# A transformer block on eight cores: head logits side by side, masks in a row, and one low part of the output weights moved behind the mixed rows

## The chip, the cores and the metric

The kernel runs on the 8 cores of one Trainium2 chip, one program for all. Each core computes 128 of the 1024 rows of the output and loads all weights itself. The metric is the device time of one execution in microseconds, that of the slowest core.

## The reference, cut to what matters

One layer of width 1024 over 1024 tokens. A projection of the normalised input feeds two mixers, their outputs are joined and projected, and a feed-forward part follows:

```python
h = rmsnorm(x, norm_mix_pre); proj = h @ w_in
gla_out = gla_mixer(...)          # 4 heads, chunked gated linear attention
dsa_out = dsa_mixer(...)          # 4 heads of 128, shared keys and values
mixed = concatenate([gla_out, dsa_out]) @ w_out
x = x + rmsnorm(mixed, norm_mix_post)
ff = square(relu(rmsnorm(x, norm_ffn_pre) @ w_ff1)) @ w_ff2
x = x + rmsnorm(ff, norm_ffn_post)
```

In `dsa_mixer` an indexer picks 256 keys for each query, and the heads take a softmax over those keys alone: `logits = q @ k * 128**-0.5`, masked, `softmax`, `p @ v`. In `gla_mixer` the output of a head is an attention inside the chunk plus a product of the decayed query with the state of all earlier tokens, normalised per head and multiplied with `silu(r)`.

## The kernel before, in words

Each core owns the last 128 rows of its rolled tokens. Products that need accuracy are made of three matmuls over a high and a low part of both factors (helper `three`, lines 368 to 370): `_hi` is the value rounded by ScalarE's copy (helper `high`, line 817), `_lo` is the rest, a subtraction on VectorE (helper `low`, line 1255) or on GpSimd (line 1110). Weights come in chunks of 128x2048 floats (1 MB), each through a raw buffer, whose next load SyncE issues only when the low part of the chunk before it in that buffer is done (`free` and `load`, line 307), and all in one written order. For the chunk WO3, the last quarter of the output weights, that next load is F2_0b; behind it in SyncE's queue stand F1_2a, F1_2b, F2_1a and F2_1b.

Every engine has its instructions in an order written out by hand, and waits for the others by counting semaphores. Nothing is reordered. The change touches the stage between the last projections and the output projection, once per core, in this order:

- TensorE (PE): `logits(0)`, `logits(1)` (each head six matmuls of 512 columns into a pair of PSUM banks, 4 and 5 or 6 and 7, by turns), `turning`: eight transposes of `own_gla` (line 642), `state(0)` (16 recorded matmuls, line 629), `logits(2)`, `logits(3)`, the chunk attention (lines 653 and 656), `state(1)`. A third head's logits need bank 4 and 5 back, so they wait for the mask of head 0 (`masked`). Then `turn_probs(0)` to `(2)` transpose the normalised probabilities (line 679) after all four are normalised (`p_norm`); the mixer's output of the chunk follows (lines 691 and 695, `o_ready`), then for each of eight key tiles `kt` three matmuls with the values and the turn of tile `kt + 3`. Before tile 4 it turns `o_gla` (line 707, waits for `o_done`). Then `mix(0)` to `mix(3)` multiply the mixed rows with WO0 to WO3.
- VectorE (DVE): `mask_logits(h)` adds the mask in PSUM's place and takes the maximum (lines 1431 and 1433), `normalise(h)` multiplies by the inverse sum (lines 1437 and 1438), `probs_low(kt)` makes the low part of turned probabilities (line 1451), line 1462 makes `o_gla` from `g_ms` and `r_val`, `mix_low` the low part of the mixed rows (line 1468). `low("WO3")` stands between `probs_low(2)` and `probs_low(3)`. After the second `mix_low` come the low parts of F1_0a, F1_0b, F1_1a and F1_1b, then the weighted output (line 1489), `rstd_diag` (line 1492), on which TensorE's turn of the new rows waits (line 729), and the new rows (line 1495).
- ScalarE (ACT): the logarithm for `silu`, `v_hi` (the high part of the values, line 975), `softmax_exp(0)` (line 979), five copies out of PSUM after the turning (lines 989 and 993), `softmax_exp(1)` to `(3)`, the copies of the chunk attention (`attn_evac`), then `probs_high`, WO3's high part, and the squares of the chunk's output (`o_sq`).
- GpSimd (POOL), in this order: WO0 and WO1 low (line 1110), `r_neg` (line 1211), `r_val` times the norm weight (line 1213), `v_lo` (line 1217, waits for `v_hi_done` and the fourth `masked`), the causal cut of `attn_m` (line 1220, waits for `attn_evac`), `r_val` times `r_neg` (line 1223), WO2 low, then `g_ms` in two small instructions (lines 1226 and 1227, `o_rstd`), for which line 1462 waits.

Of the kernel before, what the change touches and what calls it, by code (L numbers as in the profile page):

```python
# [27 lines left out]
P = 128  # L28
# [10 lines left out]
DSA_HEADS, DSA_DIM = 4, 128  # L39
# [77 lines left out]
def block_program(nc, t_in, out):  # L117
    base = ExitStack()
    with base:
# [3 lines left out]
        def region(name, words, *groups):  # L123

            made = []
            for group in groups:
                with ExitStack() as stack:
                    made += [sb_in(stack)(*g) for g in group]
            base.enter_context(nc.sbuf_tensor(name, [P, words], F32))
            return made  # L130
# [67 lines left out]
        raw_x, cap, scores, _, ik_c, ik_sq, v_hi, v_lo = region(  # L198
            "score_hold", 2 * S, [("raw_x", [P, CHUNK_ELEMS])], [("cap_sb", [P, S]), ("scores", [P, S])],
            [("gap_cap", [P, S]), ("ik_c", [P, NB, IDX_DIM]), ("ik_sq", [P, NB, IDX_DIM])],  # L200
            [("v_hi", [P, NB, DSA_DIM], F32R), ("v_lo", [P, NB, DSA_DIM], F32R)])
# [163 lines left out]
        def _(pe):  # L365
# [248 lines left out]
            def logits(h):  # L614
                if h >= 2:
                    pe.wait_ge(q["masked"], h - 1)
                for hh in range(2):
                    cols = slice(hh * HALF, (hh + 1) * HALF)
                    m = three(ps[:, 4 + 2 * (h % 2) + hh, :], q_hi[:, h, :], q_lo[:, h, :], key_hi[:, cols], key_lo[:, cols],
                              True, True)  # L620
                m.then_inc(q["logit_ready"], 1)
# [19 lines left out]
            for i in range(8):  # L641
                m = pe.transpose(ps[:, 1 + i // 4, (i % 4) * P:(i % 4 + 1) * P], own_gla[:, i // 2, (i % 2) * P:(i % 2 + 1) * P],
                                 ident)
                if i % 4 == 3:
                    m.then_inc(q["gla_t_ready"], 1)
            pe.wait_ge(q["r_done"], 1)
            state(0)
            logits(2)
            logits(3)

            pe.wait_ge(q["gla_t_evac"], 2)
            for t in range(2):
# [144 lines left out]
        def _(act):  # L797
# [173 lines left out]
            act.activation(r_neg[:], r_val[:], ACT.Relu, scale=-1.0)  # L971
            link(act.activation(r_log[:], r_log[:], ACT.Exp, scale=-1.0))
            act.activation(r_log[:], r_log[:], ACT.Ln, bias=1.0).then_inc(q["silu_log"], 1)
            act.wait_ge(q["key_roped"], 2)
            act.copy(v_hi[:], kv_n[:, :, P:256]).then_inc(q["v_hi_done"], 1)

            def softmax_exp(h):
                act.wait_ge(q["masked"], h + 1)
                act.activation(prob[:, h, :], prob[:, h, :], ACT.Exp, bias=p_bias[:, h:h + 1], scale=DSA_DIM ** -0.5,
                               accum_out=p_sum[:, h:h + 1]).then_inc(q["exp_done"], 1)  # L980

            softmax_exp(0)

            act.wait_ge(q["own_zero"], 1)
            act.wait_ge(q["gla_t_ready"], 1)
# [5 lines left out]
            m.then_inc(q["gla_t_evac"], 1)  # L991
            act.wait_ge(q["gla_t_ready"], 2)
            act.copy(gla_k_t[:], ps[:, 2, :].rearrange("p (t i) -> p t i", t=4)).then_inc(q["gla_t_evac"], 1)
            softmax_exp(1)
            softmax_exp(2)
            softmax_exp(3)
            act.wait_ge(q["silu_sum"], 1)
            act.activation(r_neg[:], r_neg[:], ACT.Exp, scale=-1.0).then_inc(q["silu_exp"], 1)
            act.wait_ge(q["attn_ready"], 1)
# [243 lines left out]
        def _(dve):  # L1243
            seq = [0]

            def link(ins):

                seq[0] += 1
                ins.then_inc(q["v_chain"], 1)
                dve.wait_ge(q["v_chain"], seq[0])  # L1250

            def low(n):
                dve.wait_ge(q["w_hi"], INDEX[n] + 1)
                hi, lo = split_of(n)
                dve.tensor_tensor(lo, raw_of(n), hi.bitcast(F32), ALU.subtract).then_inc(q["low_v"], 1)  # L1255
# [118 lines left out]
            for j in range(2 * IDX_HEADS):  # L1374
                hh, h = j // IDX_HEADS, j % IDX_HEADS
# [52 lines left out]
            def mask_logits(h):  # L1428
                dve.wait_ge(q["logit_ready"], h + 1)
                bank = 4 + 2 * (h % 2)  # L1430
                link(dve.tensor_tensor_reduce(prob[:, h, :], ps[:, bank:bank + 2, :].rearrange("p a b -> p (a b)"), scores[:],  # L1431
                                              1.0, LOWEST, ALU.add, ALU.max, p_max[:, h:h + 1]))
                dve.tensor_scalar(p_bias[:, h:h + 1], p_max[:, h:h + 1], -(DSA_DIM ** -0.5), None, ALU.mult).then_inc(q["masked"], 1)
# [3 lines left out]
                link(dve.reciprocal(p_inv[:, h:h + 1], p_sum[:, h:h + 1]))  # L1437
                dve.tensor_scalar(prob[:, h, :], prob[:, h, :], p_inv[:, h:h + 1], None, ALU.mult).then_inc(q["p_norm"], 1)

            mask_logits(0)  # L1440
            mask_logits(1)
            normalise(0)
            mask_logits(2)
            mask_logits(3)
            normalise(1)
            normalise(2)
            normalise(3)
# [5 lines left out]

            for kt in range(3):
                probs_low(kt)
            low("WO3")
            probs_low(3)
            dve.wait_ge(q["o_rstd"], 1)
            dve.wait_ge(q["silu_done"], 1)
# [6 lines left out]
            def mix_low(i, bank):  # L1466
                dve.wait_ge(q["mix_hi_done"], i + 1)
                dve.tensor_tensor(mix_lo[:, 4 * i:4 * i + 4, :], ps[:, bank, :].rearrange("p (k n) -> p k n", k=4),
                                  mix_hi[:, 4 * i:4 * i + 4, :].bitcast(F32), ALU.subtract).then_inc(q["mix_lo_done"], 1)
# [4 lines left out]
            probs_low(6)  # L1474
            probs_low(7)
            mix_low(1, 6)
            ff_low = [n for n in CHUNKS[FF_FIRST:] if LOW_ON[n] == "V"]

            def low_upto(last):
# [139 lines left out]
```

## Time and profile before

| | us |
|---|---|
| median of 3 runs | 292.09 |
| lowest and highest run | 291.55 and 308.92 |
| the profiled execution, its own time | 291.44 |
| span of its slowest core (core 5) | 289.6 |
| spans of the eight cores | 286.5 to 289.6 |
| PE busy | 259.4 (90%) |
| DVE, ACT, POOL busy | 229.8 (79%), 177.4 (61%), 106.1 (37%) |

The span runs from the first to the last instruction of a core. The profiled execution's own time is 1.8 us more than the span of its slowest core. All rows below are of core 5; their times count from its span's start. "Busy" of an instruction includes what it waits for after it has been dispatched, so a duration can hold a hidden wait.

### The profile page before, as it was taken

Reading aid. Unit: us, or ns where it says so; the run is one execution under the profiler, and the core shown is the slowest. Engines: PE = TensorE matmul, PEld = TensorE weight load, DVE = VectorE, ACT = ScalarE, POOL = GpSimd, SP = SyncE. Lnnn points to the kernel's source line nnn. Section 1 sums busy time; section 2 is a strip of 40 time slices with the busy share of each in tenths; the row PEclk is TensorE's granted clock in tenths of the full one; section 3 lists DMA queues with packets and bytes.
Section 4 is the critical chain, followed back from the end, with each engine's and each line's share of the span. In section 5 each row is a group of like instructions: output and inputs, shape, how many; then the busy total and the mean of one; then the engine's idle time right before and its main releaser. Section 6 shows DMA issues by size and latency. Waiting matters only on the chain.

```text
span 289.6 us, 3770 instructions; the slowest of 8 cores (286.5 to 289.6 us)
## 1 busy us (share of the span) xinstructions
PE 259.4 (90%) x1452; PEld 220.2 (76%) x1452; DVE 229.8 (79%) x299; ACT 177.4 (61%) x220; POOL 106.1 (37%) x79
## 2 busy tenths in 40 slices
PE   0379996989999989999999879999999999999991
PEld 0258996979799969986488757888888888888870
DVE  0479959797999999999878686993999788787632
ACT  2788336376844614114679747695988688878700
POOL 0000035322978999699996950033000000000001
PEclk9989999899999999999999999999999999999997
DMA  6994982040074333679667456647499999999201
GB/s 156 306 321 142 318 311 110 1 145 3 0 254 183 146 143 149 193 263 305 256 210 295 148 195 242 251 184 251 167 336 327 301 327 343 354 329 363 95 0 74
DMA packets 10218, 61.54 MB, mean 212 GB/s; under 512 B 1636, under 2 KB 2008, under 8 KB 3416
## 3 DMA queue, kind: packets, MB, share of 16 engines
q1 hardware_dynamic: 10200, 61.30, 61.3%
q8 instruction: 11, 0.18, 0.2%
q14 instruction: 7, 0.06, 0.1%
HBM read 60.77 MB, written 0.52 MB: 212 GB/s over the span
## 4 chain that ended last, share of the span: by engine, by line
PE 57%; POOL 14%; DMA 9%; DVE 8%; ACT 6%; issue 4%; SPq 0%; DVEq 0%; POOLq 0%; ACTq 0%
PE ps L368 16%; PE ps L369 16%; PE ps L370 16%; POOL ring_lo L1110 7%; DMA raw<-in_IQ 6%; PE ps L390 5%; DMA raw<-in_XT 3%; ACT ring_hi L817 2%; DVE ring_lo L1255 2%; PE ps L629 1%; PE ps L757 1%; POOL v_lo L1217 1%; DVE prob L1431 1%; DVE more_lo L1255 1%; POOL ak L1162 1%
## 5 line engine op out<-in xcount | busy, mean ns | idle before, releaser
L817 ACT CAST ring_hi<-raw 128x2048 fp32r<-128x2048 f32 (+1 forms) x32 | 59.6, 1884 | 12.5 <-DMA raw<-in_U 4.6
L1255 DVE TENSOR_TENSOR ring_lo<-raw,ring_hi 128x2048 fp32r<-128x2048 f32 (+1 forms) x23 | 52.4, 2297 | 18.0 <-ACT ring_hi L817 17.9
L368 PE MATMUL ps<-ring_hi,xt_hi 128*128 128x256 f32 (+1 forms) x152 | 45.4, 298 | 4.5 <-DVE gate L1330 2.5
L369 PE MATMUL ps<-ring_lo,xt_hi 128*128 128x256 f32 (+1 forms) x152 | 44.8, 295 | 0.0
L370 PE MATMUL ps<-ring_hi,xt_lo 128*128 128x256 f32 (+1 forms) x152 | 44.6, 294 | 0.0
L1110 POOL TENSOR_TENSOR ring_lo<-raw,ring_hi 128x2048 fp32r<-128x2048 f32 x9 | 42.7, 4755 | 0.5 <-ACT ring_hi L817 0.5
L1231 POOL TENSOR_SCALAR stat<-stat 128x1 f32<-128x1 f32 x3 | 2.4, 804 | 107.7 <-ACT sq_junk L1093 85.8
L1396 DVE TENSOR_SCALAR_CACHE_REDUCE junk<-scores,key 128x1024 bf16<-128x1024 f32 x32 | 40.9, 1280 | 1.1
L368 PEld LDWEIGHTS ps<-ring_hi,xt_hi 128*128 128x128 f32 x152 | 30.0, 197 | 5.8 <-DVE gate L1330 2.7
L1255 DVE TENSOR_TENSOR more_lo<-raw,more_hi 128x2048 fp32r<-128x2048 f32 x12 | 27.2, 2290 | 7.1 <-ACT more_hi L817 7.1
L369 PEld LDWEIGHTS ps<-ring_lo,xt_hi 128*128 128x128 f32 x152 | 30.0, 198 | 0.6
L370 PEld LDWEIGHTS ps<-ring_hi,xt_lo 128*128 128x128 f32 x152 | 30.0, 198 | 0.3
L817 ACT CAST more_hi<-raw 128x2048 fp32r<-128x2048 f32 x12 | 22.7, 1913 | 2.3 <-DMA raw<-in_F_5b 2.0
L421 PE MATMUL ps<-xt_hi,ring_hi 128*116 128x512 f32 x16 | 8.1, 507 | 13.9 <-ACT xt_hi L820 13.9
L368 PE MATMUL ps<-ak_hi,ring_hi 128*128 128x256 f32 x56 | 16.0, 286 | 0.4 <-POOL ak_lo L1164 0.4
L1131 POOL TENSOR_TENSOR rstd<-mean_sq,half_neg 128x8 f32<-128x8 f32 x1 | 1.7, 1655 | 40.0 <-DVE mean_sq L1299 40.0
L368 PE MATMUL ps<-ring_hi,x1t_hi 128*128 128x512 f32 x40 | 16.1, 401 | 0.0
L369 PE MATMUL ps<-ak_lo,ring_hi 128*128 128x256 f32 x56 | 15.8, 283 | 0.0
L370 PE MATMUL ps<-ak_hi,ring_lo 128*128 128x256 f32 x56 | 15.8, 283 | 0.0
L368 PE MATMUL ps<-ring_hi,ht_hi 128*128 128x512 f32 x40 | 15.7, 392 | 0.0
L370 PE MATMUL ps<-ring_hi,x1t_lo 128*128 128x512 f32 x40 | 15.6, 391 | 0.0
L370 PE MATMUL ps<-ring_hi,ht_lo 128*128 128x512 f32 x40 | 15.6, 390 | 0.0
(272 smaller groups left out, 658.5 us busy)
## 6 DMA issues: line engine op xcount, KB each, us to landing
raw<-in_WO SPq DMA_DIRECT2D x4, 1024.0 KB, 4.9
raw<-in_XT SPq DMA_DIRECT2D x3, 1024.0 KB, 7.9
raw<-in_XN SPq DMA_DIRECT2D x3, 1024.0 KB, 4.8
raw<-in_DQ SPq DMA_DIRECT2D x2, 1024.0 KB, 6.4
w_gr<-in_GR SPq DMA_DIRECT2D x2, 1024.0 KB, 8.5
w_gv<-in_GV SPq DMA_DIRECT2D x2, 1024.0 KB, 7.9
raw<-in_F_0a SPq DMA_DIRECT2D x2, 1024.0 KB, 9.2
raw<-in_F_0b SPq DMA_DIRECT2D x2, 1024.0 KB, 6.8
```

What stands on the lines that cost most here:

```text
L368: pe.matmul(out_ap, a_hi, b_hi, start=first, stop=False, skip_group_check=shared)
L369: pe.matmul(out_ap, a_hi, b_lo, start=False, stop=False, skip_group_check=shared)
L370: return pe.matmul(out_ap, a_lo, b_hi, start=False, stop=last, skip_group_check=shared)
L390: m = pe.matmul(ps[:, bank, :], own_t[:, k, :], w[:, i, :], start=(k == 0), stop=(k == KT - 1))
L421: pe.matmul(ps[0:U0_N, hh, :], u_hi[:, k, :], xt_hi[:, k, cols], start=(k == 0), stop=False)
L629: m = pe.matmul(ps[:, 3, cols], at[:, t, rows], v[:, cols], start=(t == 0 and pair == 0), stop=(t == KT - 1 and pair == 1), skip_group_che ...
L757: m = pe.transpose(ps[:, 6 + g % 2, i * P:(i + 1) * P], relu_h[:, g % 2, i * P:(i + 1) * P], ident)
L817: act.copy(split_of(n)[0], raw_of(n)).then_inc(q["w_hi"], 1)
L1110: pool.tensor_tensor(lo, raw_of(n), hi.bitcast(F32), ALU.subtract).then_inc(q["low_g"], 1)
L1162: pool.tensor_tensor(ak[:], ak[:], decay[:, p, :], ALU.mult).then_inc(q["a_weighted"], 1)
L1255: dve.tensor_tensor(lo, raw_of(n), hi.bitcast(F32), ALU.subtract).then_inc(q["low_v"], 1)
L1396: link(dve.tensor_scalar(junk[:], scores[:], thr, None, ALU.is_ge, ALU.add, accum_out=count[:]))
```

## The change

On TensorE `state(0)` and its wait for `r_done` move behind `logits(2)` and `logits(3)`, which now follow the turning. On VectorE the four `mask_logits` stand in a row ahead of the four `normalise`, and `low("WO3")` moves from behind `probs_low(2)` to behind the second `mix_low`. On ScalarE `softmax_exp(1)` follows `softmax_exp(0)` ahead of the five copies, and `v_hi` moves behind `softmax_exp(3)`. No instruction is added or removed; GpSimd's and SyncE's programs stay as they are.

```diff
--- before.py
+++ after.py
@@ -643,10 +643,10 @@
                                  ident)
                 if i % 4 == 3:
                     m.then_inc(q["gla_t_ready"], 1)
+            logits(2)
+            logits(3)
             pe.wait_ge(q["r_done"], 1)
             state(0)
-            logits(2)
-            logits(3)
 
             pe.wait_ge(q["gla_t_evac"], 2)
             for t in range(2):
@@ -971,8 +971,6 @@
             act.activation(r_neg[:], r_val[:], ACT.Relu, scale=-1.0)
             link(act.activation(r_log[:], r_log[:], ACT.Exp, scale=-1.0))
             act.activation(r_log[:], r_log[:], ACT.Ln, bias=1.0).then_inc(q["silu_log"], 1)
-            act.wait_ge(q["key_roped"], 2)
-            act.copy(v_hi[:], kv_n[:, :, P:256]).then_inc(q["v_hi_done"], 1)
 
             def softmax_exp(h):
                 act.wait_ge(q["masked"], h + 1)
@@ -980,6 +978,7 @@
                                accum_out=p_sum[:, h:h + 1]).then_inc(q["exp_done"], 1)
 
             softmax_exp(0)
+            softmax_exp(1)
 
             act.wait_ge(q["own_zero"], 1)
             act.wait_ge(q["gla_t_ready"], 1)
@@ -991,9 +990,10 @@
             m.then_inc(q["gla_t_evac"], 1)
             act.wait_ge(q["gla_t_ready"], 2)
             act.copy(gla_k_t[:], ps[:, 2, :].rearrange("p (t i) -> p t i", t=4)).then_inc(q["gla_t_evac"], 1)
-            softmax_exp(1)
             softmax_exp(2)
             softmax_exp(3)
+            act.wait_ge(q["key_roped"], 2)
+            act.copy(v_hi[:], kv_n[:, :, P:256]).then_inc(q["v_hi_done"], 1)
             act.wait_ge(q["silu_sum"], 1)
             act.activation(r_neg[:], r_neg[:], ACT.Exp, scale=-1.0).then_inc(q["silu_exp"], 1)
             act.wait_ge(q["attn_ready"], 1)
@@ -1437,11 +1437,9 @@
                 link(dve.reciprocal(p_inv[:, h:h + 1], p_sum[:, h:h + 1]))
                 dve.tensor_scalar(prob[:, h, :], prob[:, h, :], p_inv[:, h:h + 1], None, ALU.mult).then_inc(q["p_norm"], 1)
 
-            mask_logits(0)
-            mask_logits(1)
+            for h in range(DSA_HEADS):
+                mask_logits(h)
             normalise(0)
-            mask_logits(2)
-            mask_logits(3)
             normalise(1)
             normalise(2)
             normalise(3)
@@ -1453,7 +1451,6 @@
 
             for kt in range(3):
                 probs_low(kt)
-            low("WO3")
             probs_low(3)
             dve.wait_ge(q["o_rstd"], 1)
             dve.wait_ge(q["silu_done"], 1)
@@ -1474,6 +1471,7 @@
             probs_low(6)
             probs_low(7)
             mix_low(1, 6)
+            low("WO3")
             ff_low = [n for n in CHUNKS[FF_FIRST:] if LOW_ON[n] == "V"]
 
             def low_upto(last):
```

TensorE, from the end of `logits(1)` (first row) to `state(1)`, before:

```order
L370 MATMUL ps<-key_hi,q_lo 128x512
L642 MATMUL ps<-tab,own_gla 128x128 x8
L629 MATMUL ps<-w_gv,at 128x256 x8
L368 MATMUL ps<-key_hi,q_hi 128x512
...
L370 MATMUL ps<-key_hi,q_lo 128x512
L653 MATMUL ps<-qdec_bd,gla_k_t 128x256 x2
L656 MATMUL ps<-qdec_bd,gla_k_t 64x128 x2
L629 MATMUL ps<-w_gv,at 128x256 x8
```

and the same place now:

```order
L370 MATMUL ps<-key_hi,q_lo 128x512
L642 MATMUL ps<-tab,own_gla 128x128 x8
L368 MATMUL ps<-key_hi,q_hi 128x512
...
L370 MATMUL ps<-key_hi,q_lo 128x512
L629 MATMUL ps<-w_gv,at 128x256 x8
L653 MATMUL ps<-qdec_bd,gla_k_t 128x256 x2
L656 MATMUL ps<-qdec_bd,gla_k_t 64x128 x2
L629 MATMUL ps<-w_gv,at 128x256 x8
```

The first L629 row (`state(0)`) has moved behind the twelve matmuls of the two heads; all from L653 on stands where it stood.

VectorE, from the first turned probabilities to the feed-forward chunks (`ring_lo<-raw` is WO3, `more_lo` F1_0a and F1_0b, `raw_own` and `raw_at` F1_1a and F1_1b), before:

```order
L1451 TENSOR_TENSOR prob_lo<-ps,prob_hi 128x512 x3
L1255 TENSOR_TENSOR ring_lo<-raw,ring_hi 128x2048
L1451 TENSOR_TENSOR prob_lo<-ps,prob_hi 128x512
L1462 SCALAR_TENSOR_TENSOR o_gla<-ps,g_ms,r_val 128x128 x4
L1451 TENSOR_TENSOR prob_lo<-ps,prob_hi 128x512 x2
L1468 TENSOR_TENSOR mix_lo<-ps,mix_hi 128x512
L1451 TENSOR_TENSOR prob_lo<-ps,prob_hi 128x512 x2
L1468 TENSOR_TENSOR mix_lo<-ps,mix_hi 128x512
L1255 TENSOR_TENSOR more_lo<-raw,more_hi 128x2048 x2
L1255 TENSOR_TENSOR ring_lo<-raw_own,ring_hi 128x2048
L1255 TENSOR_TENSOR ring_lo<-raw_at,ring_hi 128x2048
```

and now:

```order
L1449 TENSOR_TENSOR prob_lo<-ps,prob_hi 128x512 x4
L1459 SCALAR_TENSOR_TENSOR o_gla<-ps,g_ms,r_val 128x128 x4
L1449 TENSOR_TENSOR prob_lo<-ps,prob_hi 128x512 x2
L1465 TENSOR_TENSOR mix_lo<-ps,mix_hi 128x512
L1449 TENSOR_TENSOR prob_lo<-ps,prob_hi 128x512 x2
L1465 TENSOR_TENSOR mix_lo<-ps,mix_hi 128x512
L1255 TENSOR_TENSOR ring_lo<-raw,ring_hi 128x2048
L1255 TENSOR_TENSOR more_lo<-raw,more_hi 128x2048 x2
L1255 TENSOR_TENSOR ring_lo<-raw_own,ring_hi 128x2048
L1255 TENSOR_TENSOR ring_lo<-raw_at,ring_hi 128x2048
```

WO3's low part has left the place ahead of the fourth `prob_lo` and stands ahead of the four feed-forward chunks.

ScalarE, from the last step of the logarithm to the exponential of `r_neg`, the difference:

```order
 L973 ACTIVATE r_log<-r_log 128x512
-L975 CAST v_hi<-kv_n 128x1024
-L979 ACTIVATE prob,p_sum<-prob,p_bias 128x1024
-L989 COPY qdec_bd<-ps 64x2x128 x2
-L989 COPY qfull_bd<-ps 64x2x128 x2
-L993 COPY gla_k_t<-ps 128x512
-L979 ACTIVATE prob,p_sum<-prob,p_bias 128x1024 x3
+L977 ACTIVATE prob,p_sum<-prob,p_bias 128x1024 x2
+L988 COPY qdec_bd<-ps 64x2x128 x2
+L988 COPY qfull_bd<-ps 64x2x128 x2
+L992 COPY gla_k_t<-ps 128x512
+L977 ACTIVATE prob,p_sum<-prob,p_bias 128x1024 x2
+L996 CAST v_hi<-kv_n 128x1024
```

`v_hi` has moved from the first place to the last, and a second exponential ahead of the copies.

## Rows read from the trace of the kernel before

**Rows 1.** The page, part 4: chain of work that ended last, by line.

```profile
PE ps L368 16%; PE ps L369 16%; PE ps L370 16%; POOL ring_lo L1110 7%; DMA raw<-in_IQ 6%; PE ps L390 5%; DMA raw<-in_XT 3%; ACT ring_hi L817 2%; DVE ring_lo L1255 2%; PE ps L629 1%; PE ps L757 1%; POOL v_lo L1217 1%; DVE prob L1431 1%; DVE more_lo L1255 1%; POOL ak L1162 1%
```

**Rows 2.** Timeline of PE: start us, us, operation, count, [idle before, releaser].

```profile
157.04 3.72 PE L629 MATMUL ps<-w_gv,at 128*128 128x256 f32 x16
161.95 1.50 PE L679 MATMUL ps<-tab,prob 128*128 128x128 f32 x12 [1.18 <-DVE prob L1438]
...
170.28 0.50 PE L368 MATMUL ps<-prob_hi,v_hi 128*128 128x512 f32 x1 [1.62 <-DVE prob_lo L1451]
...
172.00 0.66 PE L707 MATMUL ps<-tab,o_gla 128*128 128x128 f32 x4 [0.32 <-DVE o_gla L1462]
```

**Rows 3.** Timeline of POOL, the same columns.

```profile
152.00 1.28 POOL L1211 TENSOR_TENSOR r_neg<-r_neg,r_log 128x512 f32<-128x512 f32 x1
...
157.30 2.91 POOL L1217 TENSOR_TENSOR v_lo<-kv_n,v_hi 128x1024 fp32r<-128x1024 f32 x1 [2.31 <-DVE p_bias L1433]
...
161.23 1.70 POOL L1223 TENSOR_TENSOR r_val<-r_val,r_neg 128x512 f32<-128x512 f32 x1
162.89 4.58 POOL L1110 TENSOR_TENSOR ring_lo<-raw,ring_hi 128x2048 fp32r<-128x2048 f32 x1
...
167.56 2.12 POOL L1226 TENSOR_SCALAR g_ms<-g_ms 128x4 f32<-128x4 f32 x1
169.76 1.02 POOL L1227 TENSOR_TENSOR g_ms<-g_ms,half_neg 128x4 f32<-128x4 f32 x1
```

**Rows 4.** Timeline of DVE, the same columns.

```profile
154.31 1.23 DVE L1431 CUSTOM_DVE_ANT_0 prob<-ps,scores 128x1024 f32<-128x1024 f32 x1 [0.47 <-PE ps L370]
...
158.09 2.66 DVE L1438 TENSOR_SCALAR prob<-prob,p_inv 128x1024 f32<-128x1024 f32 x1
...
160.86 0.94 DVE L1438 TENSOR_SCALAR prob<-prob,p_inv 128x1024 f32<-128x1024 f32 x1
...
166.01 3.61 DVE L1255 TENSOR_TENSOR ring_lo<-raw,ring_hi 128x2048 fp32r<-128x2048 f32 x1 [0.89 <-ACT ring_hi L817]
...
170.82 1.13 DVE L1462 SCALAR_TENSOR_TENSOR o_gla<-ps,g_ms,r_val 128x128 f32<-128x128 f32 x4 [0.59 <-POOL g_ms L1227]
...
177.03 0.69 DVE L1468 TENSOR_TENSOR mix_lo<-ps,mix_hi 128x512 fp32r<-128x512 f32 x1 [1.68 <-ACT mix_hi L1027]
...
178.84 4.50 DVE L1255 TENSOR_TENSOR more_lo<-raw,more_hi 128x2048 fp32r<-128x2048 f32 x2 [1.12 <-ACT more_hi L817]
...
187.66 1.28 DVE L1489 TENSOR_TENSOR relu_h<-ps,w_post 128x512 f32<-128x512 f32 x2
189.17 0.28 DVE L1492 TENSOR_SCALAR rstd_diag<-tab,stat 128x128 f32<-128x128 f32 x1 [0.23 <-POOL stat L1232]
```

**Rows 5.** Two lines of POOL by source: duration ns min/median/max, first and last start.

```profile
L1110 POOL TENSOR_TENSOR ring_lo<-raw_gate,ring_hi x1: 2386/2386/2386, 126.0 to 126.0; 128x1024 fp32r<-128x1024 f32 x1
L1231 POOL TENSOR_SCALAR stat<-stat x3: 300/310/1802, 188.1 to 283.9; 128x1 f32<-128x1 f32 x3
```

**Rows 6.** Timeline of ACT.

```profile
150.09 1.03 ACT L975 CAST v_hi<-kv_n 128x1024 fp32r<-128x1024 f32 x1
151.03 1.15 ACT L979 ACTIVATE prob<-prob,p_bias 128x1024 f32<-128x1024 f32 x1
...
154.18 1.16 ACT L979 ACTIVATE prob<-prob,p_bias 128x1024 f32<-128x1024 f32 x1
```

**Rows 7.** Timelines of SyncE and ACT: the issue of F2_0b, and its high part.

```profile
169.65 0.33 SPq L307 DMA_DIRECT2D raw<-in_F_0b  x1
...
193.38 1.97 ACT L817 CAST ring_hi<-raw 128x2048 fp32r<-128x2048 f32 x1
```

**Rows 8.** Windows: length, busy us of each engine, PEclk, DMA share, GB/s.

```profile
192.00:196.00 4.00, 4.00 (x19) 3.32 (x18) 3.96 (x7) 3.35 (x5) 2.29 (x2) 1.00 0.03 12
204.00:208.00 4.00, 4.00 (x19) 3.34 (x18) 3.62 (x3) 3.97 (x5) 0.00 (x0) 1.00 0.12 29
208.00:220.00 12.00, 12.00 (x58) 9.90 (x57) 11.48 (x7) 10.46 (x8) 0.00 (x0) 1.00 1.01 345
```

## The prediction

> **What bounds the kernel now.** I read the page's chain first, then the timelines of the four engines around the change, and last the DMA windows. The chain lies mostly on TensorE's matmuls, but POOL's L1110 holds 7% of it and L1217 one more [rows 1]; these come from the stage that is changed. TensorE's timeline there shows three stops: 1.18 us before the first turned probabilities, at 161.95, put down to VectorE's last normalisation; 1.62 us before 170.28, put down to `prob_lo`; and 0.32 us before `o_gla` is turned at 172.00 [rows 2]. Together they are 3.12 us, and they are all that TensorE can gain in this stage while its work stays the same.
>
> The third stop looks small, but it says who holds the end: `o_gla` starts on VectorE at 170.82 after a wait of 0.59 for `g_ms`, and POOL's row runs without a gap from `v_lo` at 157.30 to the end of `g_ms` at 170.78 [rows 3, 4]. Had the first two stops been away, TensorE would have stood in front of `o_gla` instead. So the gain is decided on POOL, and I go through POOL's rows one by one.
>
> **POOL's durations hold hidden waits.** Four times an operation on one of the two engines VectorE and POOL is long just as the other works, and its end fits if it had only begun when the other ended:
> - `g_ms` (line 1226), 128x4 elements, takes 2.12 us from 167.56 to 169.68 [rows 3]; WO3's low part on VectorE ends at 169.62 [rows 4]. The like operation of line 1231 on 128x1 takes 0.30 us at its shortest, and 0.31 in the median [rows 5].
> - That low part takes 3.61 us from 166.01 [rows 4], where two of the same shape take 4.50 (2.25 each) [rows 4]; WO2's low part on POOL ends at 167.47 [rows 3], and 167.47 + 2.2 is 169.7.
> - A normalisation of 158.09 takes 2.66 us and another 0.94 [rows 4]; `v_lo` ends at 160.21 [rows 3].
> - `r_val` times `r_neg` takes 1.70 us [rows 3], with a normalisation until 161.80 beside it [rows 4]; the same shape took 1.28 at 152.00 [rows 3]. `v_lo` itself is 2.91, where 128x1024 took 2.39 at 126.0 [rows 3, 5].
>
> The subtractions out of PSUM that stand beside WO2's low part I count as harmless, since WO2's 4.58 us is no longer than twice the 2.39 of half its shape [rows 3, 5]. The Trainium skill (GPSIMD Engine Reference, Key points) says that POOL shares its SBUF interfaces with VectorE and contends with VectorE instructions in a two-port mode or with two SBUF inputs. WO3's low part has two SBUF inputs, so by that rule nearly all of `g_ms`'s 2.12 us is waiting; the rows agree, but no run here shows `g_ms` alone. If instead the 2.12 us were its own work, the result would be that of the third rival below.
>
> **The change part by part.**
>
> *Logits ahead of `state(0)`, masks in a row.* `state(0)` has sixteen matmuls like `state(1)`, which takes 3.72 us [rows 2]; it no longer stands ahead of the third head's logits. The third mask, which waited for TensorE until 154.31 [rows 4], can start near 151, the fourth near 152.3. The order of the six matmul groups in all is the same amount of work, so TensorE still comes to the end of `state(1)` at 160.77 (161.95 less the stop of 1.18). The four exponentials then set the normalisations. ScalarE: without `v_hi` the first one starts at 150.09; one exponential and the copies took from 151.03 to 154.18, 3.15 us; each other exponential is 1.15 [rows 6]. So the fourth starts at 150.09 + 3.15 + 2 x 1.15 = 155.54 and ends near 156.8, and the last normalisation ends near 157.8. That is 3 us ahead of 160.77: the 1.18 stop goes. If it stayed whole, the sum would still be held by POOL, so its value for the end is between 0 and 1.18, and I take 0 by itself.
>
> *`v_hi` behind the exponentials.* It starts at 155.54 + 1.15 = 156.69 and ends with its 1.03 us [rows 6] at 157.72. POOL's `v_lo` waited before for the fourth mask and started at 157.30; now it waits for `v_hi` and starts at 157.72 + 0.18 = 157.90, the 0.18 being what lay between mask and start before. That costs 0.60. Behind it stand on POOL the causal cut, `r_val`, WO2's low part and `g_ms`, so the price is paid in full on POOL. Against it, no normalisation is left beside `v_lo` or `r_val`: `v_lo` between 2.39 and 2.91, I take 2.39, gain 0.52; `r_val` between 1.28 and 1.70, I take 1.28, gain 0.42. Both lower values are rows of the same shape.
>
> *WO3's low part away from `g_ms`.* `g_ms` between 0.32 and 2.12; I take 0.32 because the like operation is that short and because the long one ends with WO3's. Gain 1.80. The second TensorE stop (1.62) goes with it, as the fourth `prob_lo` no longer stands behind 3.61 us of WO3; by TensorE's own row it can be at the fourth value tile's end 1.18 + 1.62 = 2.80 us earlier, and at `o_gla` 3.12 earlier if `o_gla` is there.
>
> *Sum at `o_gla`.* -0.60 + 0.52 + 0.42 + 1.80 = 2.14 us earlier, less than TensorE's 3.12. So TensorE turns `o_gla` at 172.00 - 2.14 = 169.86, after a stop of about 1 us. From there to the second `mix_low` the order is unchanged, and it comes 2.14 us earlier too: 174.89 in place of 177.03 [rows 4].
>
> *WO3's low part behind the mixed rows.* This is where part is paid back. Before, VectorE stood idle 1.12 us until ScalarE's high part of F1_0a was there at 178.84 [rows 4]. Now 2.2 us of WO3 stand in that place. From the start of `mix_low` it is 0.62 + 2.2 = 2.82 us to F1_0a's low part, where it was 178.84 - 177.03 = 1.81; that is +1.01. The four low parts then run without a gap into line 1489 at 187.66 [rows 4], so they carry it on. Behind that `rstd_diag` waited 0.23 us for POOL [rows 4], of which about 0.19 can be absorbed, as POOL's result comes the full 2.14 earlier. Net there: 2.14 - 1.01 + 0.19 = 1.32 us earlier. TensorE's turn of the new rows waits for just this. WO3's product is the last of four in the mix, with 36 matmuls of 512 columns ahead of it, so it does not wait.
>
> *The loads behind it.* SyncE issues F2_0b at 169.65 when WO3's low part is done [rows 7]; now that is at 174.89 + 0.62 + 2.2 = 177.7, and F1_2a, issued before at 172.69 behind it, follows at once. F2_0b is wanted at 193.38 [rows 7]; 15 us remain for it. The DMA is empty (share 0.03) at 192 to 196 and again (0.12) at 204 to 208, and only then stays full, 1.01 [rows 8]. Five chunks issued from 177.7 to about 185, at the 345 GB/s of the full stretch 3.04 us each, have landed by 177.7 + 5 x 3.04 = 192.9 at the rate alone, near 195 with the way to landing. I cost it at nothing; cover is the empty stretch at 204. From x1 on everything then shifts by 1.32: the full DMA stretch starts after an empty one, so it moves with the work.
>
> *Total.* 291.44 - 1.32 = 290.12 in the profiled execution's own terms. That execution lies 0.65 under the median of the runs shown and close to their lowest (291.55); two of three runs and the profile average 291.7, so a median would be 0.2 to 0.3 higher than my sum. I give 290.3.
>
> **The rivals.**
> - *TensorE holds it.* If POOL is faster than I think (the causal cut and WO2's low part too, or `v_hi` earlier), the gain at `o_gla` is the whole 3.12. Then 3.12 - 0.82 = 2.30 and 289.1 + 0.2 = 289.3. For it: TensorE's stops are all named. Against: POOL would need 1 us more than the sum, and WO2's 4.58 has nothing beside it that would go.
> - *Nothing is left of it.* The 1.18 and 1.62 us are gained on TensorE and stood out again before `o_gla`, and VectorE's four low parts start as before. For it: VectorE had only 1.12 us of idle before them. It needs a POOL gain of 0.8, for example `g_ms` at 1.4. Time 291.6.
> - *Slower: WO3 ahead of the four low parts costs more than POOL gives.* Place: VectorE between the second `mix_low` and line 1489. Price +0.82. It decides from the point where POOL's gain is under 0.82. With `g_ms` at 2.12 as its own work the gain is 0.34 and the time 291.44 + 0.48 + 0.2 = 292.1; with `v_lo` and `r_val` long as well POOL is 0.60 late, the net is +1.42 and the time 293.1. Against it: the ends that fit to 0.1 us.
> - *The late loads come out.* If the five chunks push into the stretch from 204 on, ScalarE waits for a chunk in the feed-forward part; one chunk late is up to 3.04 us, which gives 290.3 + 3.0 = 293.3 at most. Against: two empty stretches.
>
> **How the numbers follow.** Forecast 0.63; TensorE holds it 0.12; nothing left 0.12; slower by WO3's place 0.09; late loads 0.04. The range goes from 289.0 (the first rival with the scatter of runs) to 292.3, which takes in "nothing left" and the near end of the third rival. A difference of 2%, 5.8 us, is about what a measurement of this kernel can tell from no change. All cases lie inside it: the largest gain is 3.12 us, the largest loss about 3. So faster 0.01, same 0.98, slower 0.01.
>
> **What would show it right or wrong.** Line 1226 on POOL near 0.3 us; `v_lo` starting near 157.9, released by ScalarE, with about 2.4 us; no stop before the first turned probabilities; a stop of about 1 us before `o_gla` is turned, near 169.9; WO3's low part at about 2.3 us just ahead of the feed-forward chunks, with no idle between; `rstd_diag` near 187.8 with no wait for POOL. Times here count as in the profile before, if the stages ahead are alike. The prediction is wrong if line 1226 stays long, if TensorE waits in the feed-forward part for a chunk's low part, or if `rstd_diag` starts later than the 189.17 of before.

## The result, and the profile after

| | before | changed |
|---|---|---|
| median of 22 runs each, us | 300.92 | 306.99 |
| lowest and highest | 291.55 to 309.39 | 288.72 to 307.72 |
| median of the undisturbed runs | 292.16 | 289.87 |
| ratio of undisturbed runs, 95% interval | | 0.9914 [0.9889, 0.9939] |
| the profiled execution, us | 291.44 | 289.77 |
| span of its slowest core | 289.6 (core 5) | 287.9 (core 3) |

In 13 of the 22 runs of the changed kernel one or two pairs of neighbouring cores (0 and 1, 2 and 3, and so on) had a lower granted TensorE clock than the rest (0.89 against 0.99) and took about 305 us where the others took 284 to 290, and 11 of the 22 runs of the kernel before are about as long, so the plain medians count that and not the change. By the ratio of the others the changed kernel takes 0.9% less, 2.5 us of 292; the interval (1.8 to 3.2 us) leaves out zero and is far inside 2%.

The two profiles have different slowest cores, which start their stages at different times. I therefore measure from one instruction, VectorE's last step of the mask ahead of the logits, to `rstd_diag`, on the same core. I call this distance the marker. Before, on core 5, it starts here (start us, us, operation):

```profile
143.80 3.81 DVE L1425 TENSOR_TENSOR scores<-scores,cap_sb 128x1024 f32<-128x1024 f32 x1
```

and the marker is 189.17 - 143.80 = 45.37 us [rows 4]; seven of the eight cores have 45.37 to 45.40. VectorE of the changed kernel, core 3:

```profile
142.64 3.81 DVE L1425 TENSOR_TENSOR scores<-scores,cap_sb 128x1024 f32<-128x1024 f32 x1
...
149.69 1.22 DVE L1431 CUSTOM_DVE_ANT_0 prob<-ps,scores 128x1024 f32<-128x1024 f32 x1 [0.46 <-PE ps L370]
...
155.80 0.75 DVE L1438 TENSOR_SCALAR prob<-prob,p_inv 128x1024 f32<-128x1024 f32 x1
...
166.81 1.13 DVE L1459 SCALAR_TENSOR_TENSOR o_gla<-ps,g_ms,r_val 128x128 f32<-128x128 f32 x4 [1.09 <-POOL g_ms L1227]
...
173.02 0.69 DVE L1465 TENSOR_TENSOR mix_lo<-ps,mix_hi 128x512 fp32r<-128x512 f32 x1 [1.69 <-ACT mix_hi L1027]
173.63 2.28 DVE L1255 TENSOR_TENSOR ring_lo<-raw,ring_hi 128x2048 fp32r<-128x2048 f32 x1
175.83 4.49 DVE L1255 TENSOR_TENSOR more_lo<-raw,more_hi 128x2048 fp32r<-128x2048 f32 x2
...
184.63 1.28 DVE L1487 TENSOR_TENSOR relu_h<-ps,w_post 128x512 f32<-128x512 f32 x2
185.95 0.29 DVE L1490 TENSOR_SCALAR rstd_diag<-tab,stat 128x128 f32<-128x128 f32 x1
```

The marker is now 185.95 - 142.64 = 43.31, and 43.28 to 43.33 on all eight cores: 2.07 us less. Each row answers to one of [rows 4]. The third mask starts 7.05 us behind the first row in place of 10.51, the last normalisation is short (0.75) and done long before TensorE wants it. WO3's low part takes 2.28 in place of 3.61 and stands in the gap ahead of the feed-forward chunks, where the idle time of 1.12 has gone. `rstd_diag` waits for nobody.

POOL of the same core, to be set against [rows 3]:

```profile
156.63 2.36 POOL L1217 TENSOR_TENSOR v_lo<-kv_n,v_hi 128x1024 fp32r<-128x1024 f32 x1 [3.23 <-ACT v_hi L996]
158.94 0.64 POOL L1220 TENSOR_SCALAR_AFFINE_SELECT attn_m<-attn_m 128x512 f32<-128x512 f32 x1
159.56 1.28 POOL L1223 TENSOR_TENSOR r_val<-r_val,r_neg 128x512 f32<-128x512 f32 x1
160.80 4.59 POOL L1110 TENSOR_TENSOR ring_lo<-raw,ring_hi 128x2048 fp32r<-128x2048 f32 x1
165.47 0.19 POOL L1226 TENSOR_SCALAR g_ms<-g_ms 128x4 f32<-128x4 f32 x1
165.75 1.03 POOL L1227 TENSOR_TENSOR g_ms<-g_ms,half_neg 128x4 f32<-128x4 f32 x1
```

The causal cut was in the kernel before (core 5):

```profile
160.15 1.10 POOL L1220 TENSOR_SCALAR_AFFINE_SELECT attn_m<-attn_m 128x512 f32<-128x512 f32 x1
```

The same six instructions, and four have become shorter: `v_lo` 2.91 to 2.36, the causal cut 1.10 to 0.64, `r_val` 1.70 to 1.28, `g_ms` 2.12 to 0.19. WO2's 4.59 has not. TensorE, with [rows 2]:

```profile
159.43 1.47 PE L679 MATMUL ps<-tab,prob 128*128 128x128 f32 x12
...
167.99 0.66 PE L707 MATMUL ps<-tab,o_gla 128*128 128x128 f32 x4 [0.74 <-DVE o_gla L1459]
...
186.29 2.05 PE L729 MATMUL ps<-rstd_diag,relu_h 128*128 128x128 f32 x16 [1.22 <-DVE rstd_diag L1490]
```

The stops of 1.18 and 1.62 us are gone, the one before `o_gla` has grown from 0.32 to 0.74, and `o_gla` is turned 25.35 us behind the first row of VectorE, before 28.20: 2.85 us earlier. The last row is where part goes back: TensorE now waits 1.22 us for `rstd_diag`. Before, this row was:

```profile
189.51 2.05 PE L729 MATMUL ps<-rstd_diag,relu_h 128*128 128x128 f32 x16 [0.47 <-DVE rstd_diag L1492]
```

From `rstd_diag` to the last squares (line 1093) all cores but two of the kernel before took 91.3 to 91.4 us; in this execution five of the eight still do, but cores 1, 7 and 3 take 92.2, 91.9 and 92.9. The profiled execution gains only 1.67 us, but not because of this alone: core 5, which loses nothing there, has the same span as core 3, 287.9, as it comes to the mask step 0.37 us later than before (144.17 in place of 143.80). Core 3 comes there early, at 142.64, and loses that lead behind `rstd_diag`. Its TensorE waits, from 190 us on (us in total, times, longest):

```profile
PE ps L368 <- DVE ht_lo L1503: 1.5, 2, 1.0
```

and the chain that ended last, in order of time (start us, us, what), runs over transfers there, which the chain of the kernel before does not from 190 us on:

```profile
228.94 1.93 ACT more_hi L817
230.89 2.31 DVE more_lo L1255
233.21 14.94 DMA raw<-in_F_5a
248.17 1.92 ACT more_hi L817
250.11 2.30 DVE more_lo L1255
252.43 15.29 DMA raw<-in_F_7a
...
272.73 2.29 DVE more_lo L1255
275.02 0.61 DVE ht_lo L1503
```

### The profile page after: what moved, and what is told of

It is laid out like the page before. It is cut to its first block, busy times and chain, and to the rows that moved or that the text cites. A ratio compares the mean times of both kernels' runs of the same rounds, so it can differ in the third digit from the quotient of the medians.

```text
span 287.9 us, 3770 instructions; the slowest of 8 cores (284.3 to 287.9 us)
## 1 busy us (share of the span) xinstructions
PE 259.0 (90%) x1452; PEld 219.2 (76%) x1452; DVE 226.2 (79%) x299; ACT 176.4 (61%) x220; POOL 103.2 (36%) x79
## 4 chain that ended last, share of the span: by engine, by line
PE 33%; DMA 20%; DVE 17%; POOL 12%; ACT 11%; issue 5%; SPq 0%; DVEq 0%; POOLq 0%; ACTq 0%
PE ps L368 9%; PE ps L370 9%; PE ps L369 9%; POOL ring_lo L1110 7%; DMA raw<-in_IQ 6%; DMA raw<-in_F_7a 5%; DMA raw<-in_F_5a 5%; DVE more_lo L1255 4%; PE ps L390 4%; DVE ring_lo L1255 3%; DMA raw<-in_XT 3%; ACT ring_hi L817 2%; ACT more_hi L817 2%; ACT prob L977 1%; DVE scores L1425 1%
## 5 line engine op out<-in xcount | busy, mean ns | idle before, releaser
L1255 DVE TENSOR_TENSOR ring_lo<-raw,ring_hi 128x2048 fp32r<-128x2048 f32 (+1 forms) x23 | 51.1, 2238 | 17.7 <-ACT ring_hi L817 17.6
L368 PE MATMUL ps<-ring_hi,xt_hi 128*128 128x256 f32 (+1 forms) x152 | 45.1, 297 | 2.6 <-POOL ring_lo L1110 1.4
L370 PE MATMUL ps<-ring_hi,xt_lo 128*128 128x256 f32 (+1 forms) x152 | 44.6, 293 | 0.0
L369 PE MATMUL ps<-ring_lo,xt_hi 128*128 128x256 f32 (+1 forms) x152 | 44.5, 293 | 0.0
L421 PE MATMUL ps<-xt_hi,ring_hi 128*116 128x512 f32 x16 | 7.5, 471 | 14.4 <-ACT xt_hi L820 14.4
L421 PEld LDWEIGHTS ps<-xt_hi,ring_hi 128*116 128x116 f32 x16 | 3.3, 208 | 16.2 <-issue 12.6
```

What stands on the lines that cost most here:

```text
L368: pe.matmul(out_ap, a_hi, b_hi, start=first, stop=False, skip_group_check=shared)
L369: pe.matmul(out_ap, a_hi, b_lo, start=False, stop=False, skip_group_check=shared)
L370: return pe.matmul(out_ap, a_lo, b_hi, start=False, stop=last, skip_group_check=shared)
L421: pe.matmul(ps[0:U0_N, hh, :], u_hi[:, k, :], xt_hi[:, k, cols], start=(k == 0), stop=False)
```

## The experiments

Seven further kernels ran, four of them more than once, and so did the kernel before and the changed kernel. The chips differed: on some, TensorE's clock was granted at about 0.92 on all cores. Where that reaches the stage in question, a marker can't be set against 45.37, and I say so.

**One part undone: WO3's low part back between the third and fourth `prob_lo`.**

```diff
             for kt in range(3):
                 probs_low(kt)
+            low("WO3")
             probs_low(3)
...
             mix_low(1, 6)
-            low("WO3")
```

> The change with one part undone: VectorE's low part of WO3 is back between the third and the fourth prob_lo. Marker: from the start of the last mask step ahead of the logits (VectorE, line 1425) to the start of rstd_diag on the same core; it is 45.37 us before and 43.30 changed. Theory (WO3's low part on VectorE and POOL's work take turns on the way to SBUF): WO3's low part takes over 3 us again, g_ms on POOL (line 1226) takes about 2 us instead of 0.19, o_gla comes about 2.0 us later than in the changed kernel, and since WO3 no longer stands ahead of the feed-forward low parts the marker is 44.5, 0.9 under before. Rival (g_ms was long for another reason, WO3's place only queues the fourth prob_lo): line 1226 stays near 0.2 and the marker is near 42.5.

**One part alone: in the kernel before, only that low part moved.**

```diff
-            low("WO3")
             probs_low(3)
...
             mix_low(1, 6)
+            low("WO3")
```

> The kernel before with one part of the change: only WO3's low part moved behind the second mix_low. Theory: g_ms falls from 2.12 to about 0.2 us, the stop of 1.62 us before the fourth value tile goes, the stop of 1.18 before the turned probabilities stays, o_gla comes 1.9 us earlier, 1.0 is paid back at the feed-forward low parts and 0.19 absorbed: marker 44.3 against 45.37 before, 43.30 changed. Rival (WO3's move gives nothing alone because the first stop holds TensorE): marker 45.4 or more.

Both ran on a chip with the clock at 0.92; ratios 0.9914 [0.988, 0.9949] and 0.9936 [0.9909, 0.9963]. In the first `g_ms` took 1.3 to 2.1 us again, in the second 0.19 on all cores, but the markers (45.3 to 46.0 and 45.2 to 46.6) are lengthened by the clock. A repeat of each fell on such a chip too:

> The changed kernel with WO3's low part back between the third and the fourth prob_lo, once more, since in the run before this one TensorE's granted clock lay at 0.92 of full speed on all cores and the marker could not be compared. Where the clock is granted in full from 140 to 190 us: theory (SBUF turns between VectorE and POOL) g_ms near 2 us and the marker (start of the last mask step to start of rstd_diag) 44.5; rival marker 42.5.

> The kernel before with only WO3's low part moved, once more at full clock. Theory: g_ms 0.19 us, the stop of 1.18 us stays, marker 44.3. Rival (nothing alone): 45.4.

There `g_ms` took 1.3 to 2.1 us in the first and 0.19 in the second, and the markers are 45.2 to 45.6 and 44.9 to 46.6. Both kernels then ran beside the kernel before and the changed kernel on one chip.

> The kernel before, unchanged, as the yardstick on the chip of the three runs beside it. Marker (start of the last mask step to start of rstd_diag) 45.4 if the clock is granted in full, more if not.

> The changed kernel, unchanged, on the same chip: marker 2.07 us under the kernel before (as on the first chip), v_lo started by v_hi, g_ms 0.19 us.

> The kernel before with only WO3's low part moved. Theory: marker 1.1 under the kernel before on this chip (1.92 from g_ms, less 1.0 on VectorE, plus 0.19 absorbed). Rival (nothing alone): 0.

> The changed kernel with WO3's low part back. Theory: marker 0.9 under the kernel before on this chip, g_ms near 2 us again. Rival (the rest of the change needs WO3's move to gain at all): 0.

As a yardstick the first two failed: TensorE's clock was 0.87 to 0.93 on their cores in this stretch, unevenly, and the markers are 47.5 to 48.8 and 44.2 to 46.1. (`g_ms` took 2.12 us on all eight cores of the first and 0.19 or 0.20 on all of the second.) But core 0 of the other two was granted 1.00 for most of it. WO3's move alone, core 0, POOL and then VectorE:

```profile
154.44 2.90 POOL L1217 TENSOR_TENSOR v_lo<-kv_n,v_hi 128x1024 fp32r<-128x1024 f32 x1 [2.30 <-DVE p_bias L1433]
...
164.71 0.19 POOL L1226 TENSOR_SCALAR g_ms<-g_ms 128x4 f32<-128x4 f32 x1
```

```profile
140.94 3.80 DVE L1425 TENSOR_TENSOR scores<-scores,cap_sb 128x1024 f32<-128x1024 f32 x1
...
175.05 4.49 DVE L1255 TENSOR_TENSOR more_lo<-raw,more_hi 128x2048 fp32r<-128x2048 f32 x2
...
185.18 0.29 DVE L1492 TENSOR_SCALAR rstd_diag<-tab,stat 128x128 f32<-128x128 f32 x1
```

`v_lo` starts 13.50 us behind the first row, exactly as before, and is as long; only `g_ms` has changed. `o_gla` is turned 1.92 us earlier, and the marker is 44.24: theory 44.3. The part alone is worth 1.13 us. (The clock was down to 0.81 over its last 3 us, but from F1_0a's low part to `rstd_diag` it is 10.13 us, as in the changed kernel, 10.12.) WO3 back, core 0, POOL and VectorE:

```profile
164.98 2.12 POOL L1226 TENSOR_SCALAR g_ms<-g_ms 128x4 f32<-128x4 f32 x1
```

```profile
142.13 3.83 DVE L1425 TENSOR_TENSOR scores<-scores,cap_sb 128x1024 f32<-128x1024 f32 x1
...
163.01 4.03 DVE L1255 TENSOR_TENSOR ring_lo<-raw,ring_hi 128x2048 fp32r<-128x2048 f32 x1 [0.90 <-ACT ring_hi L817]
...
176.24 4.49 DVE L1255 TENSOR_TENSOR more_lo<-raw,more_hi 128x2048 fp32r<-128x2048 f32 x2 [1.11 <-ACT more_hi L817]
```

WO3 ends at 167.04 and `g_ms` at 167.10, as in the kernel before. The clock falls to 0.81 only from about 182 us on, so I compare at F1_0a's low part: it starts 34.11 us behind the first row, before 35.04, 0.93 less. At the same point the changed kernel has 33.19 (1.85 less) and WO3's move alone 34.11 (0.93 less). The two parts add up: 0.93 + 0.93 = 1.86. The rival of either (nothing without the other) falls, and so does the first run's rival, since `g_ms` is long again as soon as WO3's low part stands beside it.

**Logits and masks alone.** The kernel before with the two TensorE and VectorE reorderings, but `v_hi`, the exponentials and WO3 as before.

```diff
-            pe.wait_ge(q["r_done"], 1)
-            state(0)
             logits(2)
             logits(3)
+            pe.wait_ge(q["r_done"], 1)
+            state(0)
...
-            mask_logits(0)
-            mask_logits(1)
-            normalise(0)
-            mask_logits(2)
-            mask_logits(3)
+            for h in range(DSA_HEADS):
+                mask_logits(h)
+            normalise(0)
```

> The kernel before with only the two heads' logits ahead of state(0) and the four masks in a row; v_hi, the exponentials and WO3 stand as before. Theory: the stop of 1.18 us before the turned probabilities goes, v_lo starts near the fourth mask about 3.5 us earlier, the causal cut then waits for attn_evac and starts as before, cut and r_val lose about 0.9 us of hidden waits, g_ms stays at 2 us behind WO3's low part: marker 44.5 against 45.37 before. Rival (the logits and masks are off the path, POOL's chain stays whole): marker 45.4.

> The kernel before with only logits ahead of state(0) and masks in a row, once more at full clock. Theory: the cut starts as before, the hidden waits of the cut and of r_val go, g_ms stays long, marker 44.5. Rival: 45.4.

Ratio 0.9894 [0.986, 0.9928]; markers 45.1 to 45.7 with the clock at 0.92 to 0.94, so the 44.5 can't be tested by them. POOL's rows (core 0) can be read:

```profile
154.37 2.91 POOL L1217 TENSOR_TENSOR v_lo<-kv_n,v_hi 128x1024 fp32r<-128x1024 f32 x1 [0.61 <-DVE p_bias L1433]
159.66 0.64 POOL L1220 TENSOR_SCALAR_AFFINE_SELECT attn_m<-attn_m 128x512 f32<-128x512 f32 x1 [2.38 <-ACT attn_m L1004]
160.27 1.26 POOL L1223 TENSOR_TENSOR r_val<-r_val,r_neg 128x512 f32<-128x512 f32 x1
```

`v_lo` starts 11.0 us behind the mask step in place of 13.5 and is 2.91 long as before, with a normalisation beside it; the cut then waits 2.38 for ScalarE and is 0.64 long, `r_val` 1.26. So the early masks alone clear the cut and `r_val` of the normalisations, and `v_lo`'s longer time is paid out of the wait behind it; `v_hi` need not be late for that. `g_ms` took 1.3 to 1.4 us here, not the 2 expected.

In the second run core 1 was granted 1.00 from 147 to 177 us, and VectorE can be read there up to F1_0a's low part:

```profile
142.64 3.31 DVE L1425 TENSOR_TENSOR scores<-scores,cap_sb 128x1024 f32<-128x1024 f32 x1
...
176.12 4.49 DVE L1255 TENSOR_TENSOR more_lo<-raw,more_hi 128x2048 fp32r<-128x2048 f32 x2 [1.11 <-ACT more_hi L817]
```

That is 33.48 us behind the start of the mask step, 1.56 less than before. But the mask step itself is 0.50 shorter here (3.31 against 3.81); counted from its end it is 1.06 less. Either way the two reorderings alone gain at least the 0.9 of the theory, and the rival (nothing) falls.

**`v_hi` back in front, all else changed.**

```diff
             act.activation(r_log[:], r_log[:], ACT.Ln, bias=1.0).then_inc(q["silu_log"], 1)
+            act.wait_ge(q["key_roped"], 2)
+            act.copy(v_hi[:], kv_n[:, :, P:256]).then_inc(q["v_hi_done"], 1)
...
             softmax_exp(3)
-            act.wait_ge(q["key_roped"], 2)
-            act.copy(v_hi[:], kv_n[:, :, P:256]).then_inc(q["v_hi_done"], 1)
```

> The changed kernel with one part undone: v_hi back ahead of the exponentials on ScalarE. Theory (v_hi's late place holds POOL's v_lo and all behind it): v_lo starts about 3 us earlier, the causal cut then waits for attn_evac and starts 0.8 us earlier, the stop before o_gla (0.74 us) goes, marker (start of line 1425 to start of rstd_diag) 42.6 against 43.30. Rival (the late v_hi is what clears POOL of the normalisations, so its hidden waits come back): marker 43.3 or more.

At full clock: marker 42.67 to 42.71 on all eight cores against 43.30, ratio to the kernel before 0.9906 [0.9879, 0.9932]. VectorE and POOL of core 3:

```profile
141.07 3.82 DVE L1425 TENSOR_TENSOR scores<-scores,cap_sb 128x1024 f32<-128x1024 f32 x1
...
173.62 4.49 DVE L1255 TENSOR_TENSOR more_lo<-raw,more_hi 128x2048 fp32r<-128x2048 f32 x2
...
183.74 0.29 DVE L1490 TENSOR_SCALAR rstd_diag<-tab,stat 128x128 f32<-128x128 f32 x1
```

```profile
151.94 2.70 POOL L1217 TENSOR_TENSOR v_lo<-kv_n,v_hi 128x1024 fp32r<-128x1024 f32 x1
...
156.56 0.86 POOL L1220 TENSOR_SCALAR_AFFINE_SELECT attn_m<-attn_m 128x512 f32<-128x512 f32 x1 [1.92 <-ACT attn_m L1004]
```

The cut starts 15.5 us behind the mask step (16.3 in the changed kernel) and hardly a stop (at most 0.08) stands before `o_gla`. Some hidden wait does come back, as the rival said (`v_lo` 2.70 in place of 2.36, the cut 0.86 in place of 0.64), but `v_lo`'s is covered by the cut's wait for ScalarE, and the cut's 0.2 is what the gain of 0.8 at its start loses. So the late place of `v_hi` costs 0.6 us of what the rest gives; the ratio is too coarse to show it. At F1_0a's low part this kernel has 32.55, 2.49 less than before.

**WO3's low part on POOL behind `g_ms`, where POOL idles for 17 us.**

```diff
-for _n in ("U0", "XT0", "XT1", "XT2", "XT3", "KD", "IQ", "KG", "WO3"):
+for _n in ("U0", "XT0", "XT1", "XT2", "XT3", "KD", "IQ", "KG"):
...
             pool.tensor_tensor(g_ms[:], g_ms[:], half_neg[:, 0:4], ALU.pow).then_inc(q["o_rstd"], 1)
+            low("WO3")
...
             mix_low(1, 6)
-            low("WO3")
```

> The changed kernel with WO3's low part given to POOL, right behind g_ms, where POOL stands idle for 17 us. Theory (the move of WO3 to behind the mixed rows costs 1.0 us on VectorE ahead of the four feed-forward low parts, of which 0.8 reach rstd_diag): marker 42.5 against 43.30 of the changed kernel, rstd_diag waits for POOL's stat again, and F2_0b is issued some 4.5 us earlier. Rival (VectorE's place for WO3 is free, something else holds rstd_diag): marker stays 43.3.

Ratio 0.9856 [0.9825, 0.9888]. The clock was at 0.92 to 0.95, and the markers (43.4 to 44.6) are no test; `rstd_diag` waits for POOL's `stat` again. The marker is tested in the next kernel.

**Both: `v_hi` in front and WO3 on POOL.**

> The changed kernel with v_hi back ahead of the exponentials and WO3's low part on POOL behind g_ms. If the two are independent: marker 43.30 - 0.7 - 0.8 = 41.8, and the time about 1.5 us under the changed kernel. If they share one slack, marker no lower than 42.5.

> The changed kernel with v_hi back in front and WO3's low part on POOL, once more for its time. The marker at full clock was 41.9. Theory: 3.5 us under the kernel before, ratio 0.988, and 1.0 to 1.5 us under the changed kernel's ratio of 0.9914. Rival (the feed-forward part gives it back, as the DMA is full there): ratio 0.992 or more.

In the first run six cores kept the full clock and have 41.88 to 41.92. VectorE and POOL of core 5:

```profile
141.99 3.82 DVE L1426 TENSOR_TENSOR scores<-scores,cap_sb 128x1024 f32<-128x1024 f32 x1
...
173.54 4.49 DVE L1256 TENSOR_TENSOR more_lo<-raw,more_hi 128x2048 fp32r<-128x2048 f32 x2 [1.11 <-ACT more_hi L817]
...
183.90 0.29 DVE L1490 TENSOR_SCALAR rstd_diag<-tab,stat 128x128 f32<-128x128 f32 x1 [0.26 <-POOL stat L1233]
```

```profile
164.20 0.19 POOL L1226 TENSOR_SCALAR g_ms<-g_ms 128x4 f32<-128x4 f32 x1
164.47 1.02 POOL L1227 TENSOR_TENSOR g_ms<-g_ms,half_neg 128x4 f32<-128x4 f32 x1
165.47 4.59 POOL L1110 TENSOR_TENSOR ring_lo<-raw,ring_hi 128x2048 fp32r<-128x2048 f32 x1
```

The idle of 1.11 ahead of the feed-forward chunks is back, and the marker is 1.39 under the changed kernel's and 3.46 under that of before: 41.8 was expected. Against the kernel with `v_hi` in front (42.69) the 0.78 are WO3's place on VectorE. The repeat gave a ratio of 0.9882 [0.984, 0.9924] on a chip at 0.92: less time than the kernel before, but it can't be told from the changed kernel's 0.9914.

**The loads later still.** The changed kernel, with the load of F2_0b (and the four behind it) held until the output projection ends.

```diff
+                if n == "F2_0b":
+                    sp.wait_ge(q["out_ready"], 1)
                 load(n)
```

> The changed kernel with the cost of the late loads raised: the load of F2_0b, and so the four behind it, waits for the end of the output projection, about 6 to 7 us later than in the changed kernel. Theory (late loads come out in the feed-forward part, where the DMA stands full from then on): marker stays 43.30, but the stretch from rstd_diag to the last squares (line 1093), 91.3 to 92.9 us on the eight cores of the changed kernel, grows by 1 to 3 us on most cores, with TensorE waiting for ht_lo or a chunk's low part. Rival (the loads have slack, the scatter between cores is something else): the stretch stays as it is and the time is that of the changed kernel.

Markers 43.29 to 43.37. The stretch from `rstd_diag` to the last squares is 91.3 on four cores and 94.2, 92.9, 93.5 and 93.0 on the others; core 0's TensorE waits:

```profile
PE ps L370 <- DVE ht_lo L1505: 2.5, 3, 1.1
```

The ratio is 0.9955 [0.993, 0.998], 0.4% (about 1.2 us) above that of the changed kernel, but the two intervals overlap and the chips differ. On the same chip as this one ran the kernel with `v_hi` in front: medians 289.66 and 288.58, of which difference of 1.1 us the markers explain 0.6. So loads that are 7.4 us later still cost 0.5 to 1.2 us by this estimate. In this execution four cores lose 1.6 to 2.9 us in the feed-forward part, where three lost 0.5 to 1.5 in the changed kernel; the expected "most cores" did not come.

## Why the prediction was right or wrong

*The median and the range: wrong.* The forecast was 290.3 in 289.0 to 292.3, the median is 306.99. The step that failed is "a median would be 0.2 to 0.3 higher than my sum": it took the median from the lower two of three runs and left the third (308.92) out of the range. In the result 13 of the 22 runs of the changed kernel lie near 307, so the median is one of them. The median of the other nine, 289.87, lies in the range, and "same" by 2% holds.

*The size: too small.* Forecast were 1.32 us at `rstd_diag`; measured are 2.07. The mechanism (hidden waits on POOL) was right; the step that failed here is the causal cut, put at nothing without a reason. Term by term, at `o_gla` (forecast, measured):
- `v_hi` late: -0.60; `v_lo` starts 13.99 behind the mask step in place of 13.50, -0.49.
- `v_lo` shorter: 0.52; from its start to the cut 2.31 in place of 2.85, 0.54. `r_val`: 0.42 and 0.42.
- the causal cut: 0; 0.46. This is the term I missed. It began on POOL at 160.15, while the normalisation that had waited for `v_lo` ran until 160.75, and I left its row out of the four hidden waits. It is the largest part of the miss.
- `g_ms`: 1.80; 1.92, as it takes 0.19 and not the 0.32 I took from line 1231. That `g_ms`'s 2.12 us was waiting is shown by WO3's move alone and by putting WO3 back.

The sum is 2.85 in place of 2.14. *WO3 behind the mixed rows:* forecast +1.01 on VectorE with 0.19 absorbed, measured 2.81 - 1.81 = 1.00 and `rstd_diag` 0.19 closer to the weighted output; and WO3 on POOL gave 0.78 back. This term was right to 0.04.

*First stop and TensorE's order: right in the order, wrong in one bound.* The stop of 1.18 is gone, and the last normalisation ends 3 us early; the second stop is gone; the third grew to 0.74, where about 1 was forecast. POOL still held the end of the stage, not TensorE. But the three stops of 3.12 are not "all that TensorE can gain": with `v_hi` in front `o_gla` is turned 3.47 us earlier than before, and with 2.85 gained 0.74 of a stop is left. That the stop of 1.18 was worth nothing by itself is not shown by a run; the two reorderings that remove it bring 1.06 to 1.56 at F1_0a's low part, the causal cut and `r_val` included.

*`v_hi` late: a cost that bought nothing.* The forecast set its 0.60 against the hidden waits of `v_lo` and `r_val`, as if both came from it. The runs show that `r_val` and the cut lose theirs by the early masks alone, and that `v_hi` in front gives 0.61 more. At F1_0a's low part the change can be put together from this: WO3's move 0.93, all the rest 0.93, and without the late `v_hi` that rest would be 1.57 (0.93 + 0.64), if the parts add as those two do. The move of `softmax_exp(1)` ahead of the copies belongs to that rest and was not run by itself.

*The loads "cost nothing": not fully.* On five of eight cores of the profiled execution that holds; on core 3 TensorE waits 1.5 us for `ht_lo`, which in the chain above stands behind the low parts of late chunks, and such a wait is one of the signs of being wrong that the prediction named. The cover I named was the empty stretch from 204 us on. In the changed kernel it is short (length, busy us by engine, PEclk, DMA share, GB/s; core 3):

```profile
192.00:196.00 4.00, 4.00 (x19) 3.30 (x18) 2.41 (x2) 1.18 (x3) 2.78 (x2) 1.00 0.98 342
196.00:200.00 4.00, 4.00 (x21) 3.33 (x20) 1.17 (x2) 3.15 (x4) 0.00 (x0) 1.00 1.03 360
200.00:204.00 4.00, 4.00 (x20) 3.30 (x19) 4.00 (x2) 3.97 (x4) 0.00 (x0) 1.00 0.21 84
```

The stretch at 192, empty before (0.03) [rows 8], is full. Holding the loads back further took somewhat longer, which speaks for the fourth rival. Against it: with `v_hi` in front the loads are as late and all eight cores take 91.3 to 91.4. So the same late loads cost nothing in one execution and up to 1.5 us on a core in another; what share of core 3's 1.5 us is due to the late loads stays open.

*The rivals.* "TensorE holds it" came nearest in size (2.30 forecast, 2.07 measured), because the causal cut did become faster, as it supposed; but it fell by its mechanism, since the stop of 0.74 stands behind `g_ms`. "Nothing left" and "slower" fell with `g_ms` at 0.19. The runs show what WO3's low part did to `g_ms`: 2.12 us beside it and 0.19 without it. That agrees with the contention on the shared SBUF interfaces that the Trainium skill states for VectorE instructions with two SBUF inputs (GPSIMD Engine Reference, Key points). The causal cut beside a normalisation shows the same pattern, 1.10 against 0.64, and I had not looked at that row.

## What to carry to other kernels

When VectorE and POOL work in the same stage, go through every POOL row beside a VectorE operation that takes its inputs from SBUF and writes there, the short ones first: 0.19 us of work stood in the profile as 2.12. A low part moved out of such a place should go to an engine that is idle, not to the next gap on the same engine, as the 0.8 us given back here show. Undo each part of a change by itself: one of the parts here cost 0.6 us and was not needed by the others. And if one of three shown runs is 6% above the others, the range of a median has to hold that.

## What the runs showed of the hardware

The turns between VectorE and POOL go both ways, and in these rows by whole instructions: in the run with WO3 back, WO3's low part takes 4.03 us, of which WO2's on POOL (until 164.90) holds it for 1.9, and `g_ms` ends 0.06 us after it. Not every pair takes turns: in the changed kernel the low parts of the turned probabilities, which read PSUM, take 0.68 to 0.69 us each beside WO2's low part, which stays at 4.59; the same shape takes 0.69 with POOL idle (`mix_lo` at 173.02). On one of the chips the granted clock of all eight cores lay at about 0.92 over whole executions (about 303 us for the kernel before), which no profile of the first chip had shown.
